# The causal mask of a Mamba-2 scan: from a TensorE product to a relu and a triangle of ones

### What does this kernel compute?

```python
def seg_decay(acum):
    q = acum.shape[-1]
    mask = jnp.tril(jnp.ones((q, q), dtype=bool))
    diff = acum[..., :, None] - acum[..., None, :]
    return jnp.exp(jnp.where(mask, diff, -jnp.inf))
...
    acum = jnp.cumsum(adt, axis=2).transpose(0, 1, 3, 4, 2)
...
    lmat = seg_decay(acum)
    cb = jnp.einsum('bclgn,bcsgn->bcgls', cc, bc)
    y_diag = jnp.einsum('bcgls,bcgrls,bcsgrp->bclgrp', cb, lmat, xd)
```

### What was edited?

The mask product goes. The bank of a unit holds only the four products with acum of the column's token. ScalarE forms relu(acum of the row - acum of the column) for each block, drains, and takes exp of the negative over the unit's four blocks at once; `l_done` signals it to VectorE. Where the mask holds this is exp(diff), elsewhere it is exp(0) = 1. The scores of B and C, until now copied to `cbs` by ScalarE, are written there by VectorE, times a triangle of ones (`upper`). A table `acum` joins `nacum`.

```diff
@@ scan_scores (TensorE)
                 lbank = bank(c, j * MA, DECAYS[s])
-                pe.matmul(lbank[:, :], ident[:, :], mask4, start=True, stop=False,
-                          skip_group_check=True)
                 for h in range(HG):
                     last = pe.matmul(lbank[:, h * P:(h + 1) * P],
                                      adtc[:, t, gg * HG + h:gg * HG + h + 1].to_broadcast([P, P]), upper[:, :],
-                                     start=False, stop=(h == HG - 1), skip_group_check=True)
+                                     start=True, stop=True)
                 last.then_inc(l_ready, 1)
@@ front_a2 (ScalarE)
-                until(o + 20)
-                for t in range(NT):
-                    act.copy(cbs[:, 2 * t:2 * t + 2, :],
-                             turned(c, j * TA, 8 + t)[:, 0:2 * P].rearrange("p (g l) -> p g l", g=2)).then_inc(turn_free, 1)
-
@@ decays (ScalarE)
                 for h in range(HG):
-                    last = act.activation(lexp[:, s % 2, h, :], lbank[:, h * P:(h + 1) * P], ACT.Exp,
-                                          bias=nacum[:, ds(t * HEADS + j * 2 * HG + gg * HG + h, 1)])
+                    last = act.activation(lexp[:, s % 2, h, :], lbank[:, h * P:(h + 1) * P], ACT.Relu, scale=-1.0,
+                                          bias=acum[:, ds(t * HEADS + j * 2 * HG + gg * HG + h, 1)])
                 last.then_inc(main_free, 1)
+                act.drain()
+                flat = lexp[:, s % 2, :, :].rearrange("p h l -> p (h l)")
+                act.activation(flat, flat, ACT.Exp, scale=-1.0).then_inc(l_done, 1)
@@ front_dt (VectorE)
                 dve.tensor_scalar(nacum[:, :], stbank[:, 320:320 + NTH], -1.0, None, ALU.mult)
+                dve.tensor_copy(acum[:, :], stbank[:, 320:320 + NTH])
@@ scan_pre (VectorE)
-                emptied(dve, c, j * MA + DECAYS[s] + 1)
+                dve.wait_ge(l_done, n + 1)
                 dve.tensor_tensor(mm[:, s % 2, :, :], lexp[:, s % 2, :, :],
                                   cbs[:, s, :].unsqueeze(1).to_broadcast([P, HG, P]), ALU.mult).then_inc(m_done, 1)
@@ scan (VectorE)
-                unturned(dve, c, j * TA + 8)
+                for t in range(NT):
+                    unturned(dve, c, j * TA + 8 + t)
+                    dve.wait_ge(turn_ready, turns(c, j * TA + 8 + t) + 1 + TURNED)
+                    dve.tensor_tensor(cbs[:, 2 * t:2 * t + 2, :],
+                                      turn[t][:, 0:2 * P].rearrange("p (g l) -> p g l", g=2),
+                                      upper[:, :].unsqueeze(1).to_broadcast([P, 2, P]), ALU.mult).then_inc(turn_free, 1)
+                dve.drain()
                 yield from scan_pre(c, j, 0)
```

More of the change, by code:

```diff
@@ L35 @@
 EPS = 1e-5
-NEG = -1e30
 LOWEST = -3.4028234663852886e38
@@ L135, in build @@
         ident, upper, ones = sb("ident", [P, P]), sb("upper", [P, P]), sb("ones", [P, P])
-        mask = sb("mask", [P, P])
-        mask4 = mask[:, :].unsqueeze(1).to_broadcast([P, HG, P])
         iota = sb("iota", [P, NCAND])
@@ L177, in build @@
         adtc = sb("adtc", [P, NT, 2 * HG])
-        nacum, eacum, dst, cdec = (sb(n, [P, NTH]) for n in ("nacum", "eacum", "dst", "cdec"))
+        nacum, acum, eacum, dst, cdec = (sb(n, [P, NTH]) for n in ("nacum", "acum", "eacum", "dst", "cdec"))
         rms = sb("rms", [P, 4])
@@ L233, in build @@
         m_done = sem("m_done")
+        l_done = sem("l_done")
         y_ready, y_free, st_ready, st_used = sem("y_ready"), sem("y_free"), sem("st_ready"), sem("st_used")
@@ L367, in _ @@
             pool.memset(ones[:, :], 1.0).then_inc(const_made, 1)
-            pool.memset(mask[:, :], 0.0).then_inc(const_made, 1)
             pool.wait_ge(const_dma, 16 * NCONST)
             pool.memset(ident[:, :], 0.0).then_inc(const_made, 1)
-            pool.wait_ge(const_made, 3)
+            pool.wait_ge(const_made, 2)
             pool.affine_select(out=ident[:, :], in_=ident[:, :], compare_op=ALU.not_equal, fill=1.0, base=0,
@@ L374, in _ @@
             pool.affine_select(out=upper[:, :], in_=ones[:, :], compare_op=ALU.is_ge, fill=0.0, base=0,
-                               pattern=[[1, P]], channel_multiplier=-1).then_inc(const_made, 1)
-            pool.affine_select(out=mask[:, :], in_=mask[:, :], compare_op=ALU.is_ge, fill=NEG, base=0,
                                pattern=[[1, P]], channel_multiplier=-1).then_inc(const_made, 1)
@@ L686, in _ @@
             pe.wait_ge(const_dma, 16 * NCONST)
-            pe.wait_ge(const_made, 11)
+            pe.wait_ge(const_made, 9)
             pe.wait_ge(dve_ready, 1)
@@ L1428, in _ @@
                 dve.memset(pcoef[:, w, w:w + 1], 1.0 / WINDOWS[w])
-            dve.wait_ge(const_made, 11)
+            dve.wait_ge(const_made, 9)
             for w in range(4):
```

### What did one profiled run look like?

How to read it: one execution, slowest core, us unless ns; L and a number is a source line. 1 busy time by engine, 2 the same in 40 slices (tenths; PEclk the granted TensorE clock), 3 DMA queues, 4 the chain that set the end, 5 groups by cost and what they waited for, 6 DMA issues and landing times.

```text
span 4094.4 us, 40066 instructions
## 1 busy us (share of the span) xinstructions
PE 3138.0 (77%) x12048; PEld 2252.9 (55%) x12048; DVE 3044.1 (74%) x7954; ACT 913.0 (22%) x2153; POOL 2289.7 (56%) x2063
## 2 busy tenths in 40 slices
PE   7898982689987777888987777888987764555555
PEld 6777772577765444677765445766775431221122
DVE  3443179888786899887776899977776998656766
ACT  2332011334321112233411112333311111000000
POOL 0000003666665667666665667765655667777776
PEclk9899986899988888899988888989998887778788
DMA  4222426999999999999999999998999999999999
GB/s 153 85 95 84 184 107 232 340 382 361 361 372 397 337 368 363 374 359 368 365 365 380 344 369 375 374 353 347 380 370 372 344 326 350 368 366 408 384 408 359
DMA packets 338823, 1333.75 MB, mean 326 GB/s; under 512 B 37936, under 2 KB 42416, under 8 KB 309936
## 3 DMA queue, kind: packets, MB, share of 16 engines
q0 software_dynamic: 294912, 1073.87, 69.6%
q1 hardware_dynamic: 42400, 252.61, 15.7%
q10 hardware_dynamic: 1296, 4.72, 0.3%
HBM read 1326.85 MB, written 4.19 MB: 325 GB/s over the span
## 4 chain that ended last, share of the span: by engine, by line
PE 40%; DVE 27%; POOL 9%; DMA 9%; issue 7%; DVEq 5%; ACT 3%; SPq 0%; ACTq 0%; POOLq 0%
PE main L417 19%; POOL rows L393 9%; DVE rows L1314 7%; DMA rows<-ev,idx 6%; PE main L425 6%; DVE acc L1337 4%; PE turn L480 4%; DVE late L1280 4%; PE vbank L495 3%; PE main L599 2%; DMA rows<-eu,idx 2%; DVEq L1226 2%; DVE tmi L1227 1%; DVE tmi L1232 1%; DVE merged L1230 1%
## 5 line engine op out<-in xcount | busy, mean ns | idle before, releaser
L393 POOL DMA_INDIRECT rows<-eu,idx x1024 | 1122.3, 1096 | 1131.1 <-DVE idx L1294 593.8
L393 POOL DMA_INDIRECT rows<-ev,idx x1024 | 1165.4, 1138 | 644.7 <-PE vbank L495 335.0
L1314 DVE CUSTOM_DVE_ANT_0 rows<-rows,hb 128x1024 f32<-128x1024 f32 x1024 | 1248.8, 1221 | 289.6 <-DMA rows<-eu,idx 273.1
L495 PE MATMUL vbank<-rows,vdiag 128*128 128x512 f32 x1664 | 974.3, 731 | 556.1 <-DMA rows<-ev,idx 370.6
L495 PEld LDWEIGHTS vbank<-rows,vdiag 128*128 128x128 f32 x1664 | 360.6, 231 | 1090.3 <-issue 819.3
L417 PE MATMUL main<-xT,ring 128*128 128x256 f32 x3584 | 809.7, 388 | 72.1 <-ACT mm L811 68.4
L1337 DVE SCALAR_TENSOR_TENSOR acc<-rows,hact,acc 128x1024 f32<-128x1024 f32 x608 | 781.5, 1285 | 111.4 <-DMA rows<-ev,idx 97.0
L417 PEld LDWEIGHTS main<-xT,ring 128*128 128x128 f32 x3584 | 699.3, 196 | 174.2 <-issue 69.7
L779 ACT ACTIVATE vdiag<-ident,hact 128x128 f32<-128x128 f32 x416 | 140.2, 391 | 540.5 <-DVE hact L1321 522.0
L599 PE MATMUL main<-late,ring 128*128 128x256 f32 x1024 | 225.9, 382 | 13.8 <-issue 13.8
L417 PE MATMUL main<-early,ring 128*128 128x256 f32 x1024 | 228.5, 382 | 0.7 <-ACT early L921 0.7
(11 more groups left out here) (196 smaller groups left out, 2668.6 us busy)
## 6 DMA issues: line engine op xcount, KB each, us to landing
ring<-wblocks SPq DMA_DIRECT2D x224, 1024.0 KB, 8.0
rows<-eu,idx POOLq DMA_INDIRECT x1024, 6.5
rows<-ev,idx POOLq DMA_INDIRECT x1024, 6.6
xT<-xt SPq DMA_DIRECT2D x4, 1024.0 KB, 17.1
pw<-poolw SPq DMA_DIRECT2D x16, 256.0 KB, 8.1
zy<-x SPq DMA_DIRECT2D x4, 1024.0 KB, 12.4
h_out<-acc ACTq DMA_DIRECT2D x8, 512.0 KB, 7.6
craw_ln<-ln1g SPq DMA_DIRECT2D x4, 512.0 KB, 14.7
```

The lines of the kernel that those rows point to most:

```text
L393: pool.indirect_dma_start(rows[r][:, :], None, (eu, ev)[table], bass.IndirectOffsetOnAxis(ap=idx[c % 2][:, u, k:k + 1], axis=0)).then_inc( ...
L495: last = pe.matmul(vbank[half][:, :], vdiag[:, n % DIAGS, :], rows[r][:, half * 512:(half + 1) * 512], start=first, stop=False, skip_group ...
L1314: dve.tensor_tensor_reduce(r, r, hb[c % 2][:, t, :], 1.0, 0.0, ALU.mult, ALU.add, hdot[:, g % 2, k:k + 1]).then_inc(row_free, 1)
```

### How fast was the old version?

| | |
|---|---|
| time, median of 3 runs | 4078.78 us (4072.86 to 4088.03) |
| profiled execution: its own time, span | 4096.14 us, 4094.4 us |
| busy: TensorE matmul | 3138.0 us (77%) |
| busy: VectorE | 3044.1 us (74%) |
| busy: ScalarE | 913.0 us (22%) |
| busy: GpSimd | 2289.7 us (56%) |
| mask products, L449 (two records for each) | 128 of 592 ns |
| copies of the scores into cbs, L855 | 32 of 373 ns |
| mean granted TensorE clock | 0.877 |
| stretch 1716 to 1782 us (projections and convolution of one j) | TensorE busy 66.00 of 66.00 us |

### What did the forecast say?

TensorE was taken to bound the kernel up to the scan, a latency chain the scan's head, VectorE the rest; 18 us in heads plus 3 us in superchunk 0 made +21, so 4100 us, 8 in 10 between 4076 and 4118.

### Did it help?

Slower: a run takes 0.98% more time than it did.

The changed kernel takes 4119.8 us (median of 10 runs, 4111.4 to 4136.59) against 4077.47 us before (10 runs): a ratio of 1.0098, 95% interval 1.0076 to 1.0121 (the medians alone give 1.0104). By the medians it is about 42 us slower, by the ratio 40. The forecast was 4100 us, between 4076 and 4118: the side was right, the size half of what was measured, and 4119.8 us lies just above the range.

What follows compares the result with a forecast made beforehand.

Steps and rivals of the forecast that it cites:

- The head of a scan: Latency chain at each scan's start: -0.87 product, +0.60 second exp, +0.10 drain, +1.28 table load; +1.1 us, 16 times, 18 us.
- One mask product goes off the path: In the head of each scan, leaving out one mask product on TensorE shortens the chain by 0.87 us.
- The third unit in superchunk 0: No row sums there, so the exposed load and exp cost some 0.8 us more, 4 times: 3 us.
- TensorE's lower clock: TensorE, now idle longer, falls to its lower clock in places: perhaps 1 or 2 us more.
- In later units the later VectorE hides the rest: Later units of superchunks 1 to 3: exp is ready about when VectorE comes; the later VectorE hides the rest, no cost added.
- 75.8 us of TensorE work "mostly slack": TensorE loses 128 products of 592 ns, 75.8 us of its busy time, but most of that is slack.
- The way to the other side: Exp's table is loaded ahead of relu, under the wait: head 0.2 us shorter, 75.8 us of products gone, about 4074 us.

### Why the prediction had the side right and the size by half

**Main cause.** The kernel became 42 us slower (4077.47 to 4119.8) because relu stands in front of exp on ScalarE, within a chain that VectorE waits for. The forecast was 4100 us, 21 us slower, at most 4118. Exp's table load, 1.28 us, used to run while ScalarE waited for the scores; now it runs between relu and exp. With one tiny exp ahead of that wait, which loads the table early, the kernel took 4090.56 us: 29 of the 42 us are back, 31 by the ratios to the kernel before. With relu and the second pass left out and the rest of the change kept it took 4061.68 us, less than the kernel before (0.9958 of it, interval 0.9938 to 0.9979).

**The head of a scan, from the products of B and C to VectorE's first product with the decays: right.** The forecast was +1.1 us, 16 times, 18 us: less one mask product, plus a second pass, a drain and the load of exp's table. It measured +1.13 in every scan, 18.0 us. Its terms held too: early loading took 1.27 us off the head (5.34 to 4.07 in the traces' sums), the second pass and drain cost 0.72 (3.35 to 4.07), and leaving out the product together with ScalarE's copies of the scores was worth 0.86. No load stands before relu in the traces, neither behind silu (relu at 1812.54 in the changed kernel) nor behind exp. The Trainium skill, "ScalarE: Activation LUTs", section "Table sets: the hidden batching unit", says that relu is in every table set as a cheap filler; the traces agree. Exp's load took 1.28 us, and the next exp started 0.01 us after it (1815.04). The Trainium skill, "ScalarE: Activation LUTs", section "What ACT_TABLE_LOAD costs", puts a load at 1283 ns and a whole switch, with a drain, at about 2.66 us; moving the load off the path was worth 1.27 us of the head here, so the measurement decides for the smaller figure.

**"One mask product goes off the path": true only together with the copies.** The sum took 0.87 us for the product. With the product alone taken out of the kernel before, the head shrank by 0.06 us and the time was the same (4079.52 us, 1.0004, interval 0.9983 to 1.0025), since ScalarE's two copies and its load ended just when the scores did. With the copies gone as well, the two gave 0.86 us; the copies taken out alone were not run.

**The third unit in superchunk 0: the step that failed.** Superchunk 0 has no row sums beside the scan, and the forecast had 0.8 us more there for the load and exp of the third unit, 4 times, 3 us, with 1 or 2 us more in all for TensorE's lower clock. It measured 2.6 us in three scans and 4.3 in one, 12.2 us. ScalarE's part was sized well: with filler products that kept TensorE at work in its wait, and its clock at 1.00, that part grew by 0.97 us per scan. The other 8.3 us were TensorE's clock, which the forecast had mis-sized. While TensorE waited for VectorE's product of decays and scores it now idled 3.05 us (0.21 before). Three things made that wait: the mask product that had filled a part of it was gone, the load added 1.28 us (1.77 us were left with the load moved away), and the second pass and drain 0.71 (1.06 us with these gone too, and there the clock held). Behind the 3.05 us the granted clock fell to half, 1.2 GHz (0.50 from 183 to 185 us), and the products behind took 1.69, 1.17 and 7.62 us in place of 1.00, 0.65 and 7.07 in one of the scans. The last of these feeds ScalarE and, behind it, the third unit.

**"In later units the later VectorE hides the rest" of the load and the second pass: mostly.** The forecast put nothing on superchunks 1 to 3 behind the head. In 10 of their 12 scans the third unit came no later than before, counted from the first. In the other two it came 2.1 and 2.3 us later, and two scans lost 1.7 and 3.3 us behind it. The traces show how in two of these cases: ScalarE took its work in program order, so the diagonal matrices for TensorE's row sums stood behind relu, load and exp. TensorE idled for them, and its sums then took twice as long. This is the worst of them in the changed kernel (timeline; in the last row VectorE waits for TensorE), and behind it the same place in the kernel before, where TensorE idled 1.68 us and kept its clock:

```profile
2863.97 1.28 ACT L858 ACT_TABLE_LOAD   x1
2865.26 0.63 ACT L858 ACTIVATE lexp<-lexp 128x512 f32<-128x512 f32 x1
2865.80 0.68 ACT L772 ACTIVATE vdiag<-ident,hact 128x128 f32<-128x128 f32 x2
...
2866.24 3.78 PE L488 MATMUL vbank<-rows,vdiag 128*128 128x512 f32 x4 [3.51 <-ACT vdiag L772]
...
2872.49 0.42 DVE L1129 TENSOR_TENSOR yt<-ybank,eacum 128x256 f32<-128x256 f32 x1 [3.02 <-PE ybank L460]
```
```profile
2832.74 1.98 PE L495 MATMUL vbank<-rows,vdiag 128*128 128x512 f32 x4 [1.68 <-ACT vdiag L779]
```

These parts make about 6 us in the sums over the traces (+1.2 and +4.8). Early loading gave back about 5 us of this kind (2.7 in the third units, 2.2 behind them), but no run took these cases apart. Another 4 us lie between the scans, where the kernels with other changes stand between 1.3 us less and 2.6 us more than before; one trace of each can't tell them from scatter.

**75.8 us of TensorE work "mostly slack": right, though the work was less.** Taken out alone, the mask products brought no time that can be told from zero. The 75.8 us are a sum of overlapping records; TensorE's busy time fell by 53.2 us in that run (3138.0 to 3084.8).

**The way to the other side** was a table loaded ahead of relu by itself, at about 4074 us. It isn't loaded so; and when it was made to be, the time was 4090.56 us, not 4074. The head became 0.14 us shorter than before, as forecast (0.2). But from the first unit to the third of the four scans of superchunk 0 it still took 8.9 us more, for the lower clock and the second pass. That is about half of the 16.5 us; Another 4.6 us may be the round of runs: the kernel before, run beside this one, took 4082.05 us and not 4077.47. The rest stays open.

### What carries over to other kernels?

Before a function is put ahead of another on ScalarE, look at what now hides the second one's table load: if the load moves behind the first function, it lands on the path, and one tiny activation ahead of the wait can put it back. Work taken off an engine is worth only what the next releaser in the chain lets through, here ScalarE's copies and load; one off alone brought nothing here, both brought 0.86 us per scan. And ask what the removed work did for TensorE's clock: a product that fills a wait can pay for itself.

### What did the runs show of the hardware that was not expected?

What TensorE did before its clock fell, from superchunk 0, where no rows are summed beside the scan. The idle stretch is the one in front of the products with mm, and a scan counts as slowed where the part from mm to mm was over 1.5 us longer than at the full clock (12.80 us without relu, 13.77 with it):

| kernel | idle, us | scans slowed, of 4 |
|---|---|---|
| before | 0.21 | 0 |
| changed, with filler products | 0.47 | 0 |
| changed, one pass of exp | 1.06 | 0 |
| changed, table loaded early | 1.77 | 3 |
| before, product taken out | 1.86 | 2 |
| changed | 3.05 | 4 |

With 1.8 us of idle time it hit 5 of 8 scans, of which the idle stretches differed by no more than 0.1 us. The prediction had put this at 1 or 2 us in all; it was 8.3 us in superchunk 0 alone.
